# Latent attention: rotated query parts of two heads side by side, attention by pairs of heads

## What was changed

The rotated parts of two heads become one item of 128 partitions (head 2j in partitions 0 to 63, head 2j+1 in 64 to 127), so there are twelve query items for sixteen and four query rotations for eight; the rotary key, its tables and its rotation matrix lie in both halves, and the sum of squares of such an item goes by a matrix with two blocks of ones. The query weights are loaded in four tiles with their columns rearranged, by 16 transfers in place of 3. Attention goes by pairs of heads: the rotated score products of both heads are given one after the other, each on its half of the rows, and the scores of a block of the next pair stand between the two turns of the present pair's block. The score banks are indexed by the head within its pair.

```diff
-    put("rope_cos", np.cos(ang).T)
-    put("rope_sin", np.sin(ang).T)
+    put("rope_cos", np.tile(np.cos(ang).T, (2, 1)))
+    put("rope_sin", np.tile(np.sin(ang).T, (2, 1)))
...
-    put("rotT", rot.T)
+    put("rotT", np.kron(np.eye(2, dtype=np.float32), rot.T))
...
-for _h in range(AH):
-    MLA_ITEMS += [("qn", _h, 1), ("qr", _h, 1)]
+for _h in range(0, AH, 2):
+    MLA_ITEMS += [("qn", _h, 1), ("qn", _h + 1, 1), ("qr", _h // 2, 1)]
...
-        if kind == "kn":
+        if kind == "kn" and h <= AH // 2:
             seq.append(("R", h, 0))
...
-def attention_sequence():
-
-    seq = [("S", 0, k) for k in range(3)]
-    for h in range(AH):
+def attention_sequence(scores_first):
+
+    seq = [("S", 0, k, 0) for k in range(3)]
+    for j in range(AH // 2):
         for k in range(3):
-            if h + 1 < AH:
-                seq.append(("S", h + 1, k))
-            seq.append(("T", h, k))
-            if k == 0 and h:
-                seq.append(("O", h - 1, 0))
-    return seq + [("O", AH - 1, 0)]
-
-
-ATTN_SEQ = attention_sequence()
+            seq.append(("T", j, k, 0))
+            if k == 0 and j:
+                seq.append(("O", j - 1, 0, 1))
+            scores = [("S", j + 1, k, 0)] if j + 1 < AH // 2 else []
+            turned = [("T", j, k, 1)]
+            seq += scores + turned if scores_first else turned + scores
+            if k == 2:
+                seq.append(("O", j, 0, 0))
+    return seq + [("O", AH // 2 - 1, 0, 1)]
+
+
+ATTN_PE, ATTN_ACT = attention_sequence(True), attention_sequence(False)
...
-            return kr[0:ROPE, 0, 0:T] if i == 0 else qr[0:ROPE, i - 1, 0:T]
-
-        def score_bank(h, k):
-
-            return psum[:, 3 * (h % 2) + k]
+            return kr[:, 0, 0:T] if i == 0 else qr[:, i - 1, 0:T]
+
+        def score_bank(i, k):
+
+            return psum[:, 3 * i + k]
...
-                for i in range(3):
-                    load_cols(t + i, mat, 576 * i, 576 if i < 2 else 384, kc=QR // P)
+                for i in range(4):
+                    sp.wait_ge(tile_begun, t + i - RING + 2)
+                    dst = ring[:, (t + i) % RING, 0:3 * 384].rearrange("p (k n) -> p k n", k=3)
+                    src = mat[:, 384 * i:384 * (i + 1)].rearrange("(k p) (h n) -> p k h n", p=P, h=2)
+                    for h in range(2):
+                        sp.dma_start(dst[:, :, h * NOPE:(h + 1) * NOPE], src[:, :, h, 0:NOPE]).then_inc(loaded[(t + i) % RING], 16)
+                        at = 2 * NOPE + h * ROPE
+                        sp.dma_start(dst[:, :, at:at + ROPE], src[:, :, h, NOPE:]).then_inc(loaded[(t + i) % RING], 16)
...
-                            full(pe.matmul(bank(mla_job[key])[0:ROPE, 0:T], c_("rotT")[0:ROPE], turned_rope(m),
-                                           start=True, stop=True), mla_job[key])
+                            full(pe.matmul(bank(mla_job[key])[:, 0:T], c_("rotT"), turned_rope(m), start=True, stop=True), mla_job[key])
                         else:
-                            pe.matmul(rope_bank(m)[0:ROPE], c_("rotT")[0:ROPE], turned_rope(m), start=True, stop=True
+                            pe.matmul(rope_bank(m), c_("rotT"), turned_rope(m), start=True, stop=True
...
-                        stats(j, lambda k: nsq[0:rows, slots[k]], n, T2, rows)
+                        wait_free(pe, j)
+                        summed = halves_summed[:] if name in ("qr", "kr") else ones
+                        for k in range(n):
+                            last = pe.matmul(bank(j), summed, nsq[:, slots[k]], start=k == 0, stop=k == n - 1)
+                        full(last, j)
...
-                    elif name in ("qn", "qr"):
+                    elif name == "kr":
+                        t = tile_of["mla_in"] + 2
+                        mm_wide(j, t, P, lambda k: a2[:, k], DC, 256, False)
+                    elif name == "qn":
                         if h == 0:
                             pe.wait_ge(S("item_normed"), 1)
-                        t, first_ = tile_of["mla_uq"] + h // 3, name == "qn" and h % 3 == 0
-                        if first_:
+                        t = tile_of["mla_uq"] + h // 2
+                        if h % 2 == 0:
                             wait_tile(pe, t)
-                        mm_wide(j, t, 192 * (h % 3) + (P if name == "qr" else 0), rows, lambda k: cq[:, k], 3,
-                                384 if h >= 6 else 576, first_)
+                        mm_wide(j, t, P * (h % 2), lambda k: cq[:, k], 3, 384, h % 2 == 0)
+                    elif name == "qr":
+                        mm_wide(j, tile_of["mla_uq"] + h, 2 * P, lambda k: cq[:, k], 3, 384, False)
...
-                for kind, h, k in ATTN_SEQ:
+
+                def scores(j, k):
+
+                    if k == 0:
+                        pe.wait_ge(S("item_normed"), item_at("kn", 2 * j + 1) + 1)
+                        pe.wait_ge(S("rope_ready"), 2 if j == 0 else AH // 2 + 1)
+                    if j:
+                        pe.wait_ge(S("prob_exp"), 6 * (j - 1) + 2 * k + 2)
+                    else:
+                        wait_out(pe, last_job - (last_job - k) % NB)
+                        if k == 0:
+                            wait_out(pe, last_job - (last_job - 3) % NB)
+                    spans = [(k * P, 0, T2, 0)] if k < 2 else [(T + a * P, T, T, a * T) for a in range(2)]
+                    for s, (q0, k0, n, at) in enumerate(spans):
+                        for i in range(2):
+                            rows = slice(i * ROPE, (i + 1) * ROPE)
+                            pe.matmul(score_bank(i, k)[:, at:at + n], qr[rows, j, q0:q0 + P], kr[rows, 0, k0:k0 + n],
+                                      start=s == 0, stop=False, skip_group_check=True)
+                    for i in range(2):
+                        for s, (q0, k0, n, at) in enumerate(spans):
+                            last = pe.matmul(score_bank(i, k)[:, at:at + n], qn[:, 2 * j + i, q0:q0 + P],
+                                             kn[:, 2 * j + i, k0:k0 + n], start=False, stop=True, skip_group_check=True)
+                        last.then_inc(S("scores_full"), 1)
+
+                for kind, j, k, i in ATTN_PE:
+                    h, n = 2 * j + i, 6 * j + 2 * k + i
                     if kind == "S":
-                        if k == 0:
-                            pe.wait_ge(S("item_normed"), item_at("kn", h) + 1)
-                            pe.wait_ge(S("rope_ready"), h + 2 if h == 0 else AH + 1)
-                        if h == 0 or h == 1 and k == 0:
-                            wait_out(pe, last_job - (last_job - 3 * h - k) % NB)
-                        if h >= 2:
-                            pe.wait_ge(S("prob_exp"), 3 * (h - 2) + k + 1)
-                        scores = score_bank(h, k)
-                        spans = [(k * P, 0, T2, 0)] if k < 2 else [(T + a * P, T, T, a * T) for a in range(2)]
-                        for q0, k0, n, at in spans:
-                            pe.matmul(scores[:, at:at + n], qn[:, h, q0:q0 + P], kn[:, h, k0:k0 + n], start=True, stop=False)
-                            last = pe.matmul(scores[:, at:at + n], qr[0:ROPE, h, q0:q0 + P], kr[0:ROPE, 0, k0:k0 + n],
-                                             start=False, stop=True)
-                        last.then_inc(S("scores_full"), 1)
+                        scores(j, k)
                     elif kind == "T":
-                        pe.wait_ge(S("prob_ready"), 3 * h + k + 1)
-                        if 3 * h + k:
-                            pe.wait_ge(S("probT_out"), 3 * h + k)
+                        pe.wait_ge(S("prob_ready"), n + 1)
+                        if n:
+                            pe.wait_ge(S("probT_out"), n)
                         for s in range(4):
-                            last = pe.transpose(psum[:, P_TURNED, s * P:(s + 1) * P], prob[:, h % 2, k, s * P:(s + 1) * P], ident)
+                            last = pe.transpose(psum[:, P_TURNED, s * P:(s + 1) * P], prob[:, i, k, s * P:(s + 1) * P], ident)
                         last.then_inc(S("probT_full"), 1)
...
-                for kind, h, k in ATTN_SEQ:
+                for kind, j, k, i in ATTN_ACT:
+                    n = 6 * j + 2 * k + i
                     if kind == "S":
-                        act.wait_ge(S("max_ready"), 3 * h + k + 1)
-                        for a in range(1 if k < 2 else 2):
-                            n = T2 if k < 2 else T
-                            at = 2 * k + a
-                            last = act.activation(prob[:, h % 2, k, a * n:(a + 1) * n], score_bank(h, k)[:, a * n:(a + 1) * n],
-                                                  ACT.Exp, bias=smax[:, h % 2, at:at + 1], scale=ATT_SCALE,
-                                                  accum_out=smax[:, h % 2, 8 + at:9 + at])
-                        last.then_inc(S("prob_exp"), 1)
+                        for i in range(2):
+                            act.wait_ge(S("max_ready"), n + i + 1)
```

(69 more changed lines are left out.)

44 lines of the change are left out of this document (23 added, 21 removed).

## What the kernel has to compute

```python
def mla_mixer(a_lat, a_ctx, rope, w_in, q_norm_w, kv_norm_w, w_uq, w_ukv, qn_w, qr_w, kn_w, kr_w, w_o, update_ctx):
    cos, sin = rope
    def project(a):
        cq, ckv, kr = jnp.split(a @ w_in, [MLA_Q_RANK, MLA_Q_RANK + MLA_KV_RANK], axis=-1)
        q = split_heads(rms_norm(cq, q_norm_w) @ w_uq, MLA_HEADS)
        kv = split_heads(rms_norm(ckv, kv_norm_w) @ w_ukv, MLA_HEADS)
        q_nope = rms_norm(q[..., :MLA_NOPE], qn_w)      # 128 of a head
        q_rope = rms_norm(q[..., MLA_NOPE:], qr_w)      # 64 of a head
        k_nope = rms_norm(kv[..., :MLA_NOPE], kn_w)
        v = kv[..., MLA_NOPE:]
        k_rope = rms_norm(kr, kr_w)[:, None]
        return q_nope, q_rope, k_nope, k_rope, v
    ...
    qr_l = apply_axial_rope(qr_l, cos, sin)             # t * cos + rot(t) * sin
    kr_l = apply_axial_rope(kr_l, cos, sin)
    ...
    o_l = softmax_attend(q_l, k_all, v_all, scale)      # q = [q_nope, q_rope], k = [k_nope, k_rope]
    o_c = softmax_attend(q_c, k_c, v_c, scale)
    return merge_heads(o_l) @ w_o, merge_heads(o_c) @ w_o
```

## The kernel as it stood

| | before |
|---|---|
| device time, median (lowest to highest) | 2940.5 us (2940.48 to 2945.88) |
| the profiled execution's own time | 2946.55 us |
| its span | 2944.4 us |
| query and key items, 1721 to 1775 us: busy of 54.0 us | PE 54.00, VectorE 49.34, GpSimd 41.07, ScalarE 26.52 |
| key items and values, 1775 to 1820 us: busy of 45.0 us | PE 44.87, VectorE 43.93, GpSimd 26.81, ScalarE 19.25 |
| first row maximum to first output product | 1817.55 to 1904.58 us |
| attention, one head (turns at 1840.08 and 1850.78 us) | 10.7 us |

### One profiled run, no edit

The page is one execution under the profiler, slowest core; times in us unless marked ns, Lnnn a source line. Parts: engine busy times, 40 slices in busy tenths (PEclk is TensorE's granted clock), DMA queues, the critical chain, the costliest instruction groups (busy, mean ns, idle before and its releaser), DMA issues.

```text
span 2944.4 us, 50676 instructions
## 1 busy us (share of the span) xinstructions
PE 2789.1 (95%) x22443; PEld 1992.9 (68%) x22443; DVE 792.8 (27%) x1392; ACT 402.5 (14%) x787; POOL 650.1 (22%) x462
## 2 busy tenths in 40 slices
PE   7989999966889999999999899999999999999999
PEld 5846888822655565556656423548888878998888
DVE  3216210078320000000001278322221135442000
ACT  0032010010020000000000244310000021121000
POOL 0032019445200000000000064015556432430000
PEclk8999999987989999999999899989999989999999
DMA  9497454479619999999998310012222222222442
GB/s 296 144 329 270 134 158 146 149 252 326 217 54 381 359 381 380 385 374 383 381 377 315 114 43 29 15 57 86 86 86 80 93 72 86 86 72 86 149 151 86
DMA packets 363809, 564.78 MB, mean 192 GB/s; under 512 B 43684, under 2 KB 196300, under 8 KB 363468
## 3 DMA queue, kind: packets, MB, share of 16 engines
q1 hardware_dynamic: 340320, 554.19, 53.9%
q10 hardware_dynamic: 23276, 7.39, 1.1%
HBM read 557.32 MB, written 1.05 MB: 190 GB/s over the span
## 4 chain that ended last, share of the span: by engine, by line
PE 56%; issue 33%; DVE 4%; DMA 3%; DVEq 2%; ACT 1%; POOL 0%; SPq 0%; POOLq 0%; ACTq 0%
PE psum L848 17%; PE psum L1561 9%; PE psum L958 5%; PE psum L1598 4%; PE psum L1413 4%; PE psum L1640 3%; DMA ring<-in_ada_w 2%; PE psum L1120 2%; PE psum L1660 2%; DVE xm L2567 1%; DMA ring<-in_ffn_w 1%; PE psum L886 1%; PE psum L1687 1%; PE psum L859 1%; DVEq L2551 1%
## 5 line engine op out<-in xcount | busy, mean ns | idle before, releaser
L1282 PE MATMUL psum<-ring,xe 128*32 128x256 f32 x8448 | 465.7, 380 | 0.0
L848 PE MATMUL psum<-act_in,ring 128*128 128x256 f32 x1920 | 426.9, 384 | 6.3 <-DMA ring<-in_ffn_w 2.5
L848 PEld LDWEIGHTS psum<-act_in,ring 128*128 128x128 f32 x1920 | 370.3, 193 | 59.4 <-issue 4.3
L1282 PEld LDWEIGHTS psum<-ring,xe 128*32 128x32 f32 x8448 | 269.7, 110 | 182.5 <-issue 8.4
L1306 PE MATMUL psum<-ring,zs 128*32 128x256 f32 x4224 | 238.5, 381 | 4.3 <-ACT zs L2001 4.3
L2694 DVE TENSOR_TENSOR zs<-zs,psum 128x128 f32<-128x128 f32 x132 | 37.8, 288 | 643.5 <-ACT zs L1997 643.5
L3152 POOL TENSOR_TENSOR cq<-cq,nstat 128x512 f32<-128x512 f32 x3 | 3.7, 1263 | 937.1 <-DVE nstat L2768 937.1
L1306 PEld LDWEIGHTS psum<-ring,zs 128*32 128x32 f32 x4224 | 138.9, 110 | 95.2 <-issue 6.3
L3165 POOL TENSOR_TENSOR w_sums<-ring 128x512 f32<-128x512 f32 (+1 forms) x34 | 43.1, 1268 | 312.9 <-DVE ctxT L2819 140.2
L2768 DVE RECIPROCAL nstat<-nstat 128x512 f32<-128x512 f32 (+1 forms) x27 | 90.3, 3345 | 52.3 <-ACT nstat L1778 52.1
L1413 PE MATMUL psum<-a,ring 128*128 128x512 f32 (+1 forms) x224 | 98.7, 602 | 2.8 <-ACT a L2039 2.1
(11 more groups left out here) (477 smaller groups left out, 3854.8 us busy)
## 6 DMA issues: line engine op xcount, KB each, us to landing
ring<-in_moe_w SPq DMA_DIRECT2D x320, 512.0 KB, 7.0
ring<-in_ffn_w SPq DMA_DIRECT2D x98, 1024.0 KB, 5.2
ring<-in_ada_w SPq DMA_DIRECT2D x96, 1024.0 KB, 8.0
ring<-in_moe_w SPq DMA_DIRECT2D x88, 1024.0 KB, 8.2
ring<-in_hg_w_in SPq DMA_DIRECT2D x20, 1024.0 KB, 5.1
ring<-in_mlstm_w_in SPq DMA_DIRECT2D x16, 1024.0 KB, 7.7
ring<-in_moe_w SPq DMA_DIRECT2D x64, 256.0 KB, 5.4
ring<-in_mlstm_w_out SPq DMA_DIRECT2D x8, 1024.0 KB, 6.4
```

What stands on the lines that cost most here:

```text
L848: last = pe.matmul(bank(j)[:, n * T:(n + 1) * T], tile[:, k * width + n * P:k * width + (n + 1) * P], src(k), start=start and k == 0, stop ...
L1282: last = pe.matmul(psum[32 * g:32 * g + 32, r, 0:2 * P].rearrange("p (u n) -> p u n", u=2), xe[:, 2 * i + k, at:at + 32], tile[:, k, :, g ...
```

## Expected

TensorE was taken to bound the query items and VectorE the key items; 17 us from packed items plus 4 us net from pairs made 21 us off, so 2919.5 us, range 2908 to 2931 us.

## Timing with the edit

The edit saved 1.2% of the run time.

| | before | changed |
|---|---|---|
| device time, median (lowest to highest) | 2941.8 us (2940.48 to 2945.88) | 2909.15 us (2906.79 to 2909.95) |
| ratio of the times, 95% interval | | 0.9884 (0.9871 to 0.9897) |
| the profiled execution's own time, its span | 2946.55 us, 2944.4 us | 2906.79 us, 2905.0 us |
| PE, VectorE, ScalarE, GpSimd busy in the span | 2789.1, 792.8, 402.5, 650.1 us | 2747.2, 774.5, 393.9, 638.2 us |

The kernel is faster by 32.7 us of the medians, 34 us by the ratio. 21 us were forecast, and the forecast range went down to 2908 us; the ratio makes 2906.4 us of the 2940.5 us that were known of the kernel before.

A forecast was written before the change was run, and what follows sets the result against it.

The forecast's parts named there:

- Four query items less take 14.7 us off TensorE: Query items of latent attention: TensorE sets the pace at 3.67 us an item, so four fewer take away 14.7 us.
- Each rotation costs VectorE 1.6 us: Key items: VectorE leads with a period of 4.95 us, a rotation costs 1.6 us; four fewer take away 6.4 us.
- VectorE loses 19.8 us, TensorE ends the key items a little behind it, so the packed items bring 17 us: Projection: four reciprocals (13.4 us) and four rotations (6.4 us) leave VectorE; with TensorE a little behind, 17 us count.
- The pairs are worth 4 us net: Attention by pairs of heads: up to 14.6 us saved on rotated score products, less waits for copies, net 4 us.
- The waits: Attention: adjacent turns wait for ScalarE's copy, about 1 us eight times, and the last pair costs 2 us more.
- The saving: Attention: rotated products take 29 us for eight heads; two heads at once save up to 14.6 us.
- Two row halves run at once: Attention: rotated score products of two heads, in different rows of the array, run two at once, saving up to 14.6 us.
- The narrow weight loads come early enough: Query weights: narrow loads arrive in time because the DMA engines are mostly idle there; no time added.
- The way to a slower kernel: Row groups not together, 24 turns waiting 1 us each, projection held by small load packets: about 2950 us; slower 0.03.

## Review

### Why the prediction had the direction right and the size too small

The measured gain is 32.7 us of the medians (2941.8 to 2909.15 us; ratio 0.9884, interval 0.9871 to 0.9897), for a forecast of 21 us. Its main cause is less work of TensorE in latent attention: from the first query item's reciprocal to the first output product the profile went from 186.2 to 157.6 us, 28.7 us, with TensorE's busy time there down from 179.6 to 142.8 us. About 18.0 us of it come from twelve query items and four query rotations in place of sixteen and eight, and 10.7 us from attention by pairs of heads, where the score products of two heads run at once on the two halves of the rows. The step that failed is the worth of the pairs, forecast at 4 us. Point by point:

- **Four query items less take 14.7 us off TensorE: right in kind, a little small.** The query items went from 58.2 to 42.7 us, 15.5 us less. That TensorE set them was shown with the kernel before and its reciprocal halved: VectorE's busy time fell by 25.6 us, the stretch by 2.3 us. The forecast took 3.67 us off for each item and left the others as they were. But an item of the changed kernel, now always 128 wide, takes TensorE 3.43 us, so about 17.5 us of its work went (an estimate: 16 x 3.67 less 12 x 3.43 us). The stretch shows 2 us less than that, since VectorE, at 3.60 us an item, now sets it.
- **Each rotation costs VectorE 1.6 us: right in size, but worth less than that.** Four rotations put back into the changed kernel lengthened the key items by 6.4 us, from 35.4 to 41.8 us, with 5.9 us more of VectorE's work; they had been 41.0 us before the change. That run also makes the first scores wait for the last rotation, so about 0.5 us of the 6.4 is not the rotations' own. In the kernel before VectorE led by little: with the reciprocal halved the key items fell only from 41.0 to 38.7 us, with TensorE busy throughout, and the three stretches together by 2.0 us.
- **VectorE loses 19.8 us, TensorE ends the key items a little behind it, so the packed items bring 17 us: nearly right in its sum, wrong in its form.** VectorE waited only 0.15 us for the first scores, and up to there 21.2 us were gained. But TensorE had no scores ready any more, and 3.2 us came back in attention (1.3 us of them a longer spell at half clock in the last head): with attention by heads on the twelve items the attention stretch was 90.3 us, against 87.0 us before the change. Net 18.0 us. In that kernel TensorE's busy time over the three stretches is 20.3 us under the kernel before (179.6 to 159.3) and its idle time 2.3 us over it, which makes the 18.0 us. So it is TensorE's work that counts, while the forecast started from VectorE's; that the two sums came so close is in part luck.
- **The pairs are worth 4 us net: this step failed; they are worth 10.7 us (9.2 us with the half clock of the last head taken out).** The forecast had up to 14.6 us saved by running two heads' rotated products at once, and against it 10 us of waits for ScalarE's copies. Against attention by heads on the same items, TensorE's busy time in attention fell by 15.8 us (85.0 to 69.2) and its idle time grew by 5.1 us (5.2 to 10.3).
  - *The waits, the larger miss.* The copy between adjacent turns does stand on the chain, 0.61 us and 0.8 us of waiting each time, and the changed kernel's idle time is 10.3 us, as forecast. But attention by heads had idle time of its own, 5.2 us, of which 4.3 us in the last head, and the forecast put that at nothing. So only 5.1 us were added, not 10: 4.4 us before the last pair, where eight waits of about 1 us were forecast and six of 0.8 us stand, and 0.7 us in the last pair, where 2 us were forecast.
  - *The saving, right in size by luck.* Two heads at once took 9.4 us off the attention stretch and not 14.6. The rest of the 15.8 us is 1.5 us of half clock and changes of height, which were no term of the forecast's sum: the first weight load for products over 64 rows that follow products over 128, or the other way round, is not hidden and costs 0.14 to 0.20 us. By heads a head has seven such places, by pairs a block has two, so all heads pay about 10 us in the one order and 5 in the other (an estimate from the chains). The kernel by pairs with rotated and plain products in turn shows how dear both are, the changes and the halves not used at once: its attention stretch was 99.0 us, 19.4 us more than with the rotated ones grouped.
- **Two row halves run at once: right.** The four instructions of a block's rotated products take 1.06 us; with both heads on the same half, and nothing else changed, 1.91 us, and the three stretches grew by 10.2 us (12 blocks of 0.85 us). The Trainium skill, TensorEngine Tiling (Array Packing), Theoretical Speedup, gives up to twofold for a dimension of 64 or less, and the trace agrees with 1.8 times. Without this use of both halves attention by pairs would have brought 0.4 us over attention by heads (167.8 against 168.2 us), less than the 1.4 us by which these two differ in the half clock of the last head: what the better grouping saves is spent on the waits. In this sense the side-by-side products are the whole gain of the pairs.
- **The narrow weight loads come early enough: right.** No wait of TensorE in the changed kernel's list is for a weight tile of this stage, and the DMA engines are at a share of 0.30 in the query items.
- **The way to a slower kernel** (row halves not at once, six turns a pair each waiting for a copy, query items held by their loads, together 2950 us) did not come: the first condition is refuted by the 1.06 us, the last by the missing waits for loads, and of the turns' waits only 5.1 us were new.

What stays open: the medians moved by 4 us more than the three stretches. The rest lies outside them, nearly all in stages whose instructions the change leaves as they are. Their time scatters by more than that: the span less the three stretches is 2747.5 us in the profile of the changed kernel and 2750.5 to 2756.6 us in four variants of it, and 2758.2 us in the profile of the kernel before. The kernel before itself had medians of 2941.8, 2946.2 and 2944.1 us at three times. Part of the scatter is visible in a feed-forward stage far ahead, where the code is the same: its second products ran from 384 to 592 us in the profile of the kernel before and from 384 to 587 us in the one with its reciprocal halved:

```profile
L958 PE MATMUL psum<-zs,ring x352: 379/379/382, 384.3 to 592.3; 128*128 128x256 f32 x176
```
```profile
L958 PE MATMUL psum<-zs,ring x352: 379/379/382, 383.6 to 587.2; 128*128 128x256 f32 x176
```

So I do not credit the 4 us to the change, nor can I exclude that some of it is (the loads and tables at the start differ a little). A sum of 28.7 us in place of 21 would have given 2911.8 us, inside the forecast range; its low end of 2908 us left too little for scatter of this kind.

### What to carry to other kernels

Price an order of products by how often the height of the operands changes: 0.2 us a change here, nearly half of a product of 256 columns, whose two instructions take 0.43 us together. The same holds for projections: taking away the 64-wide items brought the items that stayed from 3.67 to 3.43 us of TensorE. Grouped products on different row halves nearly halve their time (1.06 for 1.91 us), but an order that allows it may put evacuations next to each other; set the waits that the old order already had against the new ones before counting them. When two engines are within a few microseconds of each other, work taken from the leader shows only up to that distance, and work that one of them had done ahead of time reappears in the next stage.

### What the runs showed of the hardware beyond what was expected

- Weight loads at a change of operand height (64 to 128 rows or back) are exposed: two instructions of 512 columns 1.05 for 0.86 us, of 256 columns 0.63 for 0.43 us.
- With four rotations added, TensorE stood for 5.2 us, and its granted clock was 0.50 in the 5.5 us that followed, which is 1.2 of 2.4 GHz: four rotated instructions took 2.08 us there and 1.06 us at full clock.
- In the last head of attention, where single turns wait for copies, the clock fell to 1.2 GHz in every profile, which cost from 1.4 to 3.0 us. Attention stretches of two kernels that differ by less than that are not told apart by one profile of each.
- A product group of 64 width or height next to one of 128 took 0.1 to 0.15 us longer in the projections too (two items 7.35 for 6.86 us).
- A reciprocal of 512 columns took 3.35 us on 64 partitions and on 128, and 1.75 us for 256 columns.
